# A block kernel on one core: the relative-bias table read straight from reversed rows, and the first loads reordered and cut finer

### What does this kernel compute?

```python
def first_block(x, ...):
    h = rms_norm(x, norm1_g[l])
    p = jnp.einsum('bsd,de->bse', h, w_in[l])
    q, k, v, gb, gc, hin, u = ...            # column ranges of p
    q = rms_norm(q, q_norm_g[l]); k = rms_norm(k, k_norm_g[l])
    y_attn = chunked_band_attention(q, k, v, rel_bias[l])
    y_conv = gated_short_conv(gb, gc, hin, conv_w[l])
    y_pool = multiscale_pool(u, pool_w[l], pool_scale[l])
    x = x + jnp.einsum('bse,ed->bsd', jnp.concatenate([y_attn, y_conv, y_pool], -1), w_out[l])
    ...

def chunked_band_attention(q, k, v, rel_bias):
    ...
    dist = qi + N_PREV_CHUNKS * CHUNK - kj
    bias = rel_bias[:, jnp.clip(dist, -REL_CLIP, REL_CLIP) + REL_CLIP]
    scores = jnp.where(valid, scores + bias, NEG_INF)
```

### Which lines change?

The bias rows are loaded as they are and reversed on VectorE at the very start, extended, and stored to DRAM; relT is then read from these rows by one DMA, where partition p begins one value later than partition p - 1. The band in DRAM is gone; relT holds its columns in the opposite order, and its readers (the mask and the bias term) step backwards. x is loaded in quarters instead of halves, the first granule in four pieces of 256 KB, each with its own split on both engines; the order on SyncE is x quarter, identity and gains, piece, x quarter, three pieces, two x quarters. The third and fourth transposes of the norm move between the products of the first granule. The masks and the other constants are loaded by SyncE behind the seventh granule; the loads of the branches move from ScalarE to GpSimd, and a small activation is put at the start of ScalarE.

```diff
+def backwards(ap):
+
+    *outer, (step, n) = [list(d) for d in ap.ap]
+    return bass.AP(ap.tensor, ap.offset + step * (n - 1), [*outer, [-step, n]])
...
-        seen[g % NRAW] += 16 * len(parts)
+        seen[g % NRAW] += 16 * len(parts) * (g > 0)
...
+        rel_in_row = scratch[0:REL_HEADS, 0:257]
         rel_row = sb("rel_row", [REL_HEADS, REL_LEN + 1], stack=layer)
...
-        rel_band_dram = nc.dram_tensor("rel_band_dram", (REL_HEADS, P, 384), F32, kind="Internal").ap()
...
-        x_in = [sem(f"x_in{h}") for h in range(2)]
...
+        x_in = [sem(f"x_in{s}") for s in range(4)]
...
+        first_in = [sem(f"first_in{kk}") for kk in range(4)]
+        first_hi, first_lo = sem("first_hi"), sem("first_lo")
...
             return sum(not o for o in is_out_job[:j + 1])
 
         LOADS = dict(
-            const=[(hcol[0:HD, :], a["g_heads"]),
-                   (hcol[HD:P, :], a["g_heads"]), (negtri[:], a["c_negtri"]), (iota[:], a["c_iota"]),
-                   (masks[:], a["c_masks"][:, :, 0, 0:P])],
+            gains=[(hcol[0:HD, :], a["g_heads"]), (hcol[HD:P, :], a["g_heads"])],
+            const=[(masks[:], a["c_masks"][:, :, 0, 0:P]), (negtri[:], a["c_negtri"]), (iota[:], a["c_iota"])],
             early=[(invcnt[:], a["c_invcnt"]), (cw[:], a["conv_w"]), (pscale[:], a["pool_scale"])],
             l1=[(fb[:], bass.AP(a["fox_b_f_2"].tensor, 0, [[0, P], [1, FOX_HEADS]]))],
             l2=[(cb_in[:], a["conv_b_in_2"]), (dw[:], a["conv_dw_2"]), (dwb[:], a["conv_dw_b_2"]),
@@ -475,12 +483,31 @@
 
         @block.sync
         def _(sp):
+            def load_x(s):
+                sp.dma_start(x[:, :, s * 256:(s + 1) * 256], tokens(a["x"][0])[:, :, s * 256:(s + 1) * 256])\
+                    .then_inc(x_in[s], 16)
+
+            def load_first(kk):
+                (src, _, kts), n = stream[0][0][0], stream[0][2]
+                sp.dma_start(raw_at(0, kts * n)[:, kk * n:(kk + 1) * n], src[:, kk, :]).then_inc(first_in[kk], 16)
+
+            load_x(0)
             sp.dma_start(ident[:], a["c_ident"]).then_inc(start_in, 16)
             sp.dma_start(gcol[:], a["g_norms"]).then_inc(start_in, 16)
-            for h in range(2):
-                sp.dma_start(x[:, :, h * 512:(h + 1) * 512], tokens(a["x"][0])[:, :, h * 512:(h + 1) * 512])\
-                    .then_inc(x_in[h], 16)
+            load_first(0)
+            load_x(1)
+            for kk in range(1, 4):
+                load_first(kk)
+            load_x(2)
+            load_x(3)
             for g, (parts, kts, n) in enumerate(stream):
+                if g == 0:
+                    continue
+                if g == NRAW:
+                    sp.wait_ge(first_lo, 3)
+                if NRAW < g <= NRAW + len(LOADS["const"]):
+                    dst, table = LOADS["const"][g - NRAW - 1]
+                    sp.dma_start(dst, table).then_inc(const_in[g - NRAW - 1], 16)
                 if g >= NRAW:
                     sp.wait_ge(lo_made, g - NRAW + 1)
                 for src, t0, count in parts:
@@ -571,6 +598,12 @@
                 chained(pool.tensor_tensor(mT[r:r + HD, k, :], cur[r:r + HD, k, 16:], invcnt[r:r + HD, k, :], ALU.mult))
 
             norm(NORM1)
+            for dst, src in LOADS["early"]:
+                pool.dma_start(dst, src).then_inc(early_in, 16)
+            pool.wait_ge(pool_zero, 1)
+            for gr in range(4):
+                r = (gr % 2) * HD
+                pool.dma_start(pool_w[r:r + HD, gr // 2, r:r + HD], a["pool_w"][0, gr]).then_inc(early_in, 16)
             heads_norm(N0K)
             heads_norm(N0Q)
             pool.wait_ge(early_in, 16 * (len(LOADS["early"]) + 4))
@@ -584,7 +617,8 @@
             for q in (N1MK, N1MQ, N1K0):
                 heads_norm(q)
             pool.wait_ge(dec_in, 32)
-            pool.wait_ge(const_in, 16 * len(LOADS["const"]))
+            for landed in const_in:
+                pool.wait_ge(landed, 16)
             for k in range(FOX_HEADS // 2):
                 pair = decay[:, 2 * k:2 * k + 2, :].rearrange("p h (c s) -> p h c s", c=3)[:, :, 0:3:2, :]
                 pool.tensor_tensor(pair, pair, mask_over(1, [2, NB]), ALU.add).then_inc(dec_masked, 1)
@@ -688,7 +722,8 @@
                 before = [i for i in range(j) if JOB_BANK.get(i) == JOB_BANK[j]]
                 if half == 0 and before:
                     copied(before[-1])
-                pe.wait_ge(lo_made, g + half + 1)
+                if g + half > 0:
+                    pe.wait_ge(lo_made, g + half + 1)
                 across(g + half, n, a_tile(name), 4 * half, outs, half == 0, half == 1, middle)
 
             def out_jobs(stage, mixed, name, fill):
@@ -780,14 +815,20 @@
 
 
             pe.wait_ge(start_in, 32)
-            for half in range(2):
-                norm_t("norm1", half, x, x_in[half], 16)
+
+            def first_t(s):
+
+                pe.wait_ge(x_in[s], 16)
+                tstep(at["norm1"]["t"] + s, [x[:, b, kt * P:(kt + 1) * P] for kt in (2 * s, 2 * s + 1) for b in range(NB)])
+
+            first_t(0)
+            first_t(1)
             g, j = at["in0"]["g"], at["in0"]["j"]
 
             def in0(k, middle=None):
 
-                if k in (0, 1):
-                    norm_ready("norm1", k)
+                if k == 1:
+                    norm_ready("norm1", 1)
                 job_half(j + k // 2, g + k - k % 2, IN0_JOBS[k // 2][1], "norm1", k % 2, middle)
 
             def q0_t(kk):
@@ -803,7 +844,18 @@
                     for k in range(2):
                         cols_t(at["hu0"]["t"] + k, proj0, [2048 + 256 * k, 2048 + 256 * k + P])
 
-            in0(0)
+            def first(kk):
+
+                if kk >= 2:
+                    first_t(kk)
+                if kk % 2 == 0:
+                    pe.wait_ge(t_dve, dve_steps(at["norm1"]["t"] + kk // 2))
+                if kk < 3:
+                    pe.wait_ge(first_lo, kk + 1)
+                else:
+                    pe.wait_ge(lo_made, 1)
+
+            in0(0, first)
             in0(1)
             in0(2)
             in0(3)
@@ -1408,21 +1460,33 @@
                     act.activation(dst, src, ACT.Copy, scale=hcol[:, gain:gain + 1]).then_inc(t_act, 1)
 
 
+            act.dma_start(rel_in_row, a["rel_bias"]).then_inc(rel_in, 16)
+            for dst, src in LOADS["gains"]:
+                act.dma_start(dst, src).then_inc(gains_in, 16)
+            act.wait_ge(eps_set, 1)
+            act.activation(warm_up[:], eps[:], ACT.Copy)
             act.wait_ge(start_in, 32)
-            for dst, src in LOADS["const"]:
-                act.dma_start(dst, src).then_inc(const_in, 16)
-            norm_hi("norm1", NORM1, 0)
-            hi_to(0)
+
+            def first_part(kk):
+
+                act.wait_ge(first_in[kk], 16)
+                cols = slice(kk * 512, (kk + 1) * 512)
+                ins = act.activation(w_hi[:, 0, cols], raw[:, 0, cols], ACT.Copy)
+                ins.then_inc(first_hi if kk < 3 else hi_made, 1)
+
+            t_hi(at["norm1"]["t"], a_at(a_hi, "norm1", 0, 2), gains(NORM1, 0))
+            first_part(0)
+            t_hi(at["norm1"]["t"] + 1, a_at(a_hi, "norm1", 2, 2), gains(NORM1, 1))
+            for kk in range(1, 4):
+                first_part(kk)
+            act.wait_ge(rel_ext, 1)
+            act.dma_start(rel_rows_dram, rel_row[:]).then_inc(rel_out, 16)
+            done[0] = 1
             norm_hi("norm1", NORM1, 1)
             hi_to(2)
+            act.wait_ge(rel_out, 16)
+            act.dma_start(relT[:], bass.AP(rel_rows_dram.tensor, 1, [[1, P], [REL_LEN + 1, REL_HEADS], [1, 384]])).then_inc(rel_back, 16)
             squares(NORM1, x, scratch)
-            act.dma_start(rel_row[:, 127:127 + 257], a["rel_bias"]).then_inc(rel_in, 16)
-            for dst, src in LOADS["early"]:
-                act.dma_start(dst, src).then_inc(early_in, 16)
-            act.wait_ge(pool_zero, 1)
-            for gr in range(4):
-                r = (gr % 2) * HD
-                act.dma_start(pool_w[r:r + HD, gr // 2, r:r + HD], a["pool_w"][0, gr]).then_inc(early_in, 16)
             act.wait_ge(rstd_made, 1)
             g, j = at["in0"]["g"], at["in0"]["j"]
 
@@ -1434,20 +1498,13 @@
             hi_to(g + 3)
             out_in0(0)
             square_heads(proj0, 512, REL_HEADS, j)
-            act.wait_ge(rel_ext, 1)
-            act.dma_start(rel_rows_dram, rel_row[:]).then_inc(rel_out, 16)
             hi_to(g + 4)
             hi_to(g + 5)
-            act.wait_ge(rel_out, 16)
-            act.dma_start(rel_band_dram, bass.AP(rel_rows_dram.tensor, P - 1, [[REL_LEN + 1, REL_HEADS], [-1, P], [1, 384]]))\
-                .then_inc(rel_band, 16)
             out_in0(1)
             square_heads(proj0, 0, REL_HEADS, j + 1)
             for k in range(2):
                 t_copy(at["k0"]["t"] + k, kT[:, 2 * k:2 * k + 2, :], GQ0 + 1)
             hi_to(g + 6)
-            act.wait_ge(rel_band, 16)
```

(48 more changed lines are left out.)

### Where does the old version spend its time?

One profiled execution on the slowest core, in us unless ns is written; L12 is line 12 of the kernel. 1 busy time (PEld: TensorE's weight loads), 2 busy tenths in 40 slices (PEclk: granted clock), 3 DMA queues, 4 the chain that ended last, 5 costly groups with the idle time before them and its releaser, 6 DMA issues.

```text
span 1806.0 us, 23347 instructions
## 1 busy us (share of the span) xinstructions
PE 1740.0 (96%) x8588; PEld 1427.8 (79%) x8588; DVE 1336.2 (74%) x1191; ACT 1161.0 (64%) x1179; POOL 63.8 (4%) x64
## 2 busy tenths in 40 slices
PE   7899999989999989889999999999999999999998
PEld 6677888877788876668888888888888888888886
DVE  5664444676554458568888898898888898888988
ACT  5545543665544358647777777777777776776775
POOL 1010000130000000020000000000000000000000
PEclk9899999999999999979999999999999999999999
DMA  9545553545556454139999989999999999999995
GB/s 340 168 151 177 186 187 123 175 154 163 189 184 192 158 174 129 39 124 360 374 326 371 366 326 365 349 346 367 344 353 370 329 370 364 325 366 348 345 368 224
DMA packets 230600, 481.74 MB, mean 267 GB/s; under 512 B 12020, under 2 KB 55560, under 8 KB 230544
## 3 DMA queue, kind: packets, MB, share of 16 engines
q1 hardware_dynamic: 220224, 470.99, 73.3%
q10 hardware_dynamic: 10320, 9.99, 1.7%
HBM read 479.08 MB, written 2.65 MB: 267 GB/s over the span
## 4 chain that ended last, share of the span: by engine, by line
PE 68%; DVE 5%; ACT 4%; issue 2%; ACTq 0%; DMA 0%; DVEq 0%; POOL 0%
PE bank L631 21%; PE bank L634 20%; PE bank L632 20%; PE bank L1179 2%; ACT w_hi L1744 1%; PE bank L1211 1%; PE bank L1066 1%; DVE x L2286 1%; DVE w_lo L2306 1%; PE bank L625 1%; DVE w_lo L1801 1%; ACT w_hi L1281 1%; ACT L1744 0%; ACT e L1363 0%; ACT dwq L1656 0%
## 5 line engine op out<-in xcount | busy, mean ns | idle before, releaser
L2306 DVE TENSOR_TENSOR w_lo<-raw,w_hi 128x2048 fp32r<-128x2048 f32 x336 | 764.3, 2289 | 118.5 <-ACT w_hi L1744 115.7
L1744 ACT ACTIVATE w_hi<-raw 128x2048 fp32r<-128x2048 f32 x336 | 639.3, 1920 | 173.3 <-PE bank L634 173.2
L1801 DVE TENSOR_TENSOR w_lo<-raw,w_hi 128x2048 fp32r<-128x2048 f32 (+3 forms) x118 | 256.0, 2173 | 150.9 <-ACT w_hi L1281 150.5
L631 PE MATMUL bank<-w_hi,xg_hi 128*128 128x512 f32 x896 | 355.7, 397 | 5.9 <-DVE w_lo L2306 4.4
L634 PE MATMUL bank<-w_hi,xg_lo 128*128 128x512 f32 x896 | 350.5, 391 | 0.0
L632 PE MATMUL bank<-w_lo,xg_hi 128*128 128x512 f32 x896 | 349.9, 391 | 0.0
L631 PE MATMUL bank<-w_hi,a_hi 128*128 128x512 f32 (+3 forms) x672 | 263.1, 391 | 12.5 <-DVE a_lo L2165 4.4
L1281 ACT ACTIVATE w_hi<-raw 128x2048 fp32r<-128x2048 f32 (+3 forms) x118 | 213.1, 1811 | 91.9 <-PE bank L634 85.5
L634 PE MATMUL bank<-w_hi,a_lo 128*128 128x512 f32 (+3 forms) x672 | 256.1, 381 | 0.0
L632 PE MATMUL bank<-w_lo,a_hi 128*128 128x512 f32 (+3 forms) x672 | 256.0, 381 | 0.0
L631 PEld LDWEIGHTS bank<-w_hi,xg_hi 128*128 128x128 f32 x896 | 169.0, 189 | 42.4 <-DVE w_lo L2306 7.3
(11 more groups left out here) (229 smaller groups left out, 1695.3 us busy)
## 6 DMA issues: line engine op xcount, KB each, us to landing
raw<-in_moe_w_gate SPq DMA_DIRECT2D x114, 1024.0 KB, 7.0
raw<-in_moe_w_up SPq DMA_DIRECT2D x113, 1024.0 KB, 7.1
raw<-in_moe_w_down SPq DMA_DIRECT2D x112, 1024.0 KB, 6.5
raw<-in_w_mlp SPq DMA_DIRECT2D x32, 1024.0 KB, 5.2
raw<-in_ffn_w_gate SPq DMA_DIRECT2D x22, 512.0 KB, 3.8
raw<-in_ffn_w_up SPq DMA_DIRECT2D x22, 512.0 KB, 4.8
raw<-in_ffn_w_down SPq DMA_DIRECT2D x11, 1024.0 KB, 4.8
raw<-in_w_in SPq DMA_DIRECT2D x10, 1024.0 KB, 12.2
```

Of the source, the lines that this page charges most:

```text
L631: pe.matmul(o, hi, h, start=start, stop=False)
L1744: act.activation(w_hi[:, g % NSPLIT, :], raw_at(g, GRAN), ACT.Copy).then_inc(hi_made, 1)
L1801: dve.tensor_tensor(w_lo[:, g % NSPLIT, 0:n], raw_at(g, n), w_hi[:, g % NSPLIT, 0:n].bitcast(F32), ALU.subtract).then_inc(lo_made, 1)
L2306: dve.tensor_tensor(w_lo[:, g % NSPLIT, :], raw_at(g, GRAN), w_hi[:, g % NSPLIT, :].bitcast(F32), ALU.subtract).then_inc(lo_made, 1)
```

### How fast was the old version?

| | |
|---|---|
| time, median of 3 runs | 1808.86 us (1807.48 to 1809.58) |
| profiled execution, its time and its span | 1807.76 us, 1806.0 us |
| TensorE matmul busy | 1740.0 us, 96% of the span |
| VectorE busy, ScalarE busy | 1336.2 us (74%), 1161.0 us (64%) |
| GpSimd busy | 63.8 us (4%) |
| DMA, mean over the span | 267 GB/s |
| split of a granule, mean of the costliest group | ScalarE 1920 ns, VectorE 2289 ns |

### What was expected?

TensorE was taken to set the pace around the change, with VectorE and ScalarE having room to follow. 1808.9 - 11.7 (table) - 2.0 (beginning) + 1.7 (reappearing waits) = 1796.9 us; predicted 1797 us, range 1789 to 1803.

### Did it help?

New time over old: 0.9938, so faster.

The changed kernel takes 1797.70 us, median of 5 runs (1795.61 to 1799.63), against 1808.86 us: a ratio of 0.9938, 95% interval 0.9924 to 0.9953, so 8.5 to 13.7 us less. Its profiled execution is the slowest of the five (1799.63 us), so its trace shows less of the gain than the median.

The account below looks back on a forecast made before the run.

Parts of the forecast that it names:

- The sum for the table, 11.7 us: Around scores and probabilities: TensorE waits of 5.1 and 2.2 us and slow stretches of about 2.8 and 1.6 us vanish.
- the four terms: Before first scores and first probability transposes: waits 5.1 and 2.2 us, slow clock behind them about 2.8 and 1.6 us.
- the table's load is issued some 30 us earlier: Table load ahead of the first scores: issued some 30 us earlier, it should have landed long before them.
- The beginning, counted as 2 us of gain: First product: starts near 8 us instead of 14.08, a stall of some 4 us before its second half, 2 us gained.
- 1.7 us taken off for waits that reappear later in the layer: Later in the layer: waits that reappear take 1.7 us off the gain.
- GpSimd's seven loads as the way to a slower kernel: Head roots: seven loads delay them, the beginning's stall keeps the clock low, gain eaten, about 1811 us; slower 0.03.

Follow-up runs that it names:

- the beginning alone: The changed kernel with the table's three DMAs put back at their old places, x quarters, granule pieces and load order kept as changed: 1808.47 us, 0.9999 of before.

### Why was the prediction right, and which of its terms were not?

The main cause is the band. Before, the bias table came through two large DMAs one after the other, a band written to DRAM (issued at 34.25 us, done 15.4 us later) and its load (6.9 us more), and VectorE could use it only at 56.53 us. The two issues in the kernel before:

```profile
34.25 0.77 ACTq L1442 DMA_DIRECT2D rel_band_dram<-rel_rows_dram  x1
49.62 0.40 ACTq L1450 DMA_DIRECT2D relT<-rel_band_dram  x1
```

With the table alone changed, read from the rows by one DMA issued at the old place, and everything else as before, the kernel took 1795.80 us, 0.9932 of the time before (0.9918 to 0.9945), the whole gain of the change (0.9938, 0.9924 to 0.9953).

- **The sum for the table, 11.7 us: two pauses of TensorE (5.1 us for the copy of qT, 2.2 us for the first probabilities) and the clock lost behind them.** Right in size: from the copy of the second product to that of the fourth the changed kernel wins 11.6 us, as does the kernel with the table alone changed, and in the stretches that had been slow the granted clock is 1.00. A microsecond or two of it belongs to this one execution of the kernel before, for that stretch takes 40.9 us there and 39.2 us with the beginning alone changed. But the four terms are no four gains. With idle products put into both pauses of the kernel before, the clock stayed at 1.00 and the time was 0.9992 of before (0.9983 to 1.0002), a time that contains their overrun of 1.2 us past the end of the second pause: clock given back alone was waited off again, since the first pause ends when the band lies in DRAM and what follows it waits for the table that is loaded from that band. The sum holds because one cause, the late chain, took all four. The Trainium skill, "TensorE: Matmul & The Clock Gate", section "HAM oscillation — how this bites in real kernels", describes waits for DMA that send TensorE back to its lower clock; this trace agrees, with 0.50 behind the 5.1 us pause and 1.00 there once it was filled.
- **That the table's load is issued some 30 us earlier.** True (16.5 us against 49.6 us), but not what counts: issued at 34.94 us it landed 11.8 us later and cost VectorE 0.56 us. Early issue with the band kept gave 1804.66 us, 0.9975 of before (0.9964 to 0.9986): the band took 23.7 us among the weights, and the table came at 53.16 us. No wait for the copy of qT was left there, and TensorE still stood 2.2 us for the bias and 3.4 us for probabilities, so freeing ScalarE from the band would not have been enough. What the early issue gives is room, 16 us of it.
- **The beginning, counted as 2 us of gain.** Here the step failed. The beginning alone took 0.9999 of the time before (0.9990 to 1.0009). The prediction named the reason and did not price it: the first product starts 5.8 us sooner (8.26 us against 14.08 us), TensorE then stands 3.75 us until the second granule is split on two engines in turn, and behind that pause the granted clock is 0.50. The second half of the product begins 1.5 us sooner than before and takes 2.7 us longer, and the first product is copied out 1.2 us later.
- **1.7 us taken off for waits that reappear later in the layer.** None did: the lead of 10.6 us at the fourth copy is the same at the output projection. From 110 us on TensorE's waits of the kernels before and after add up to 42.0 us each, and the leads of single traces drift in either direction, to 8.2 us at the end of the changed kernel and from 11.3 us to 13.0 us with the table alone. This error and the one before nearly cancel, which is why the forecast of 1797 us lies so near: that is luck. The table's term alone, 1808.9 - 11.7, gives 1797.2 us.
- **GpSimd's seven loads as the way to a slower kernel.** They did no harm: GpSimd had issued them by 28.4 us and then waited 4.0 us for the sums, the first heads' roots began at 32.67 us against 31.50 us before, and TensorE waited 0.2 us ahead of the transposes that need them, as before.

Why the band was long is shown in part. Begun at the old place and written with its 128 rows outermost it took 12.0 us, against 15.4 to 17.6 us in the four traces with its 8 heads outermost, and the kernel took 1806.45 us against 1809.29 us. The Trainium skill, "DMA: Bandwidth & Descriptors", section "Rules for kernel authors", says that an outermost dimension of fewer than 16 confines a DMA to at most that many engines; the busy share of 0.53 from 44 to 46 us of the kernel before agrees (with reversed rows it is 0.53 again with heads outermost and 1.01 with rows outermost, weights moving beside the band in each), though no row here shows the engines one by one. The rest of its length was not taken apart, and a band with rows outermost that is also begun early was not run.

### What carries over to other kernels?

A table that is built by a chain of DMAs costs the length of the chain: take a transfer out of the chain before moving the chain forward. Where two pauses of one engine hang on the same late chain, count what one cause is worth, not the pauses and the clock one by one. An earlier start of the first product is worth only what the second piece of its data allows.

### What was not expected of the hardware?

The granted clock did not follow pauses of like length in the same way. The pause for f_sb takes 2.7 us in both kernels; windows of TensorE behind it, first of the kernel after and then of the kernel before:

```profile
127.00:131.00 4.00, 4.00 (x12) 0.57 0.48 197
```

```profile
137.00:140.00 3.00, 2.70 (x12) 1.00 0.86 336
```

After it the clock fell in the one and held in the other. In these two executions this gave back 1.5 us of the lead, from 10.6 us to 9.1 us; it says nothing of the change, for the pause takes 2.7 us in all eight kernels profiled here, and behind it the clock fell in two of them (the changed kernel, and that of before with idle products in its pauses) and held at 1.00 in the other six, the one with the table alone among them. Also, one DMA read 1.5 MB as rows of which each begins one value behind the last (4 bytes), into 128 partitions, in 11.8 us beside the weight stream, no longer than the 12.0 us in which the same bytes were written as a band to DRAM.
